# Attention of a decoder trunk: value products per duo of heads, and the causal mask added by VectorE

## What was changed

The unit is dropped. Each duo gets its own value products, 128 columns wide, four steps after its scores, so that three times as many instructions do the same products. The transposes come three steps after the scores in place of two, and the transposed probabilities have three places that turn round per duo. ScalarE copies the transposed head 0 at the start of its step, ahead of the exponents. TensorE's causal mask products are gone; VectorE adds the mask to the last 128 columns of both heads in the bank, and waits for that before the maximum.

```diff
-        TURN_LAG, PIECE_LAG = 2, 1
+        TURN_LAG, VALUE_LAG, PT_PLACES = 3, 4, 3
...
-        def pt_place(att, unit, e):
-            u, pitch = att["units"][unit], att["pitch"]
-            at = pitch * (2 * (unit % 2) + e)
-            return att["pt"][:, at:at + u["chunks"] * u["cols"]].rearrange("p (c x) -> p c x", x=u["cols"])
+        def pt_place(att, u, e):
+            at = 1024 * (u["nth"] % PT_PLACES) + 512 * e
+            return att["pt"][:, at:at + u["n"]].rearrange("p (c x) -> p c x", x=P)
...
         def pe_att(pe, att, sm, before=no_prep):
...
-                for n, c0, c1 in pieces[k] if k < len(pieces) else ():
-                    u = units[n]
-                    if c0 == 0:
-                        pe.wait_ge(*after(sm, "pt_act", u["last_duo"] + 1))
-                        pe.wait_ge(*after(sm, "pt_dve", u["last_duo"] + 1))
...
-                    for c in range(c0, c1):
+                v = k - VALUE_LAG
+                if 0 <= v < len(duos) and duos[v]["block"] is None:
+                    u = duos[v]
+                    pe.wait_ge(*after(sm, "pt_act", v + 1))
+                    pe.wait_ge(*after(sm, "pt_dve", v + 1))
...
+                    cols = slice(u["pos"] * P, (u["pos"] + 1) * P)
+                    chunks = u["n"] // P
+                    for c in range(chunks):
                         for e in range(2):
-                            mm = nc.tensor.matmul(ps[HD * e:HD * e + HD, u["out"] % 2, 0:u["cols"]], u["v"](c, e),
-                                                  pt_place(att, n, e)[:, c, :],
...
+                            mm = nc.tensor.matmul(ps[HD * e:HD * e + HD, u["out"] % 2, cols], u["v"](c, e), pt_place(att, u, e)[:, c, :],
+                                                  start=u["opens"] and c == 0, stop=u["last"] and c == chunks - 1,
+                                                  skip_group_check=True)
+                    mm.then_inc(sm["summed"], 1)
...
         def act_att(act, att, sm, before):
...
+                v = k - TURN_LAG
+                if 0 <= v < len(duos):
+                    att_copy(act, 0, att, sm, v)
                 if k < len(duos):
...
-                v = k - TURN_LAG
-                if 0 <= v < len(duos):
-                    att_copy(act, 0, att, sm, v)
...
         def dve_att(dve, att, sm, before):
...
                     else:
+                        if u.get("causal"):
+                            last = ps[:, 2 + 2 * (k % 2):4 + 2 * (k % 2), u["n"] - P:u["n"]]
+                            chained(nc.vector.tensor_tensor(last, last, strided(cst[:, C_CAUS + 384:C_CAUS + 385], (0, 2), (1, P)), ALU.add))
                         nc.vector.reduce_max(stat[:, r:r + 2], duo_banks(k, u["n"]), AX, negate=True).then_inc(sm["max_ready"], 1)
...
         def tile_duo(p, i, br, r):
...
-                            yield ps[:, bank + e, 0:n], a[half], b[half], x == 0, False
-                    for e in range(2):
-                        yield ps[:, bank + e, n - P:n], ident_r, caus_r, False, True
+                            yield ps[:, bank + e, 0:n], a[half], b[half], x == 0, x == 2
```

More of the change, by code:

```diff
@@ L1314, in att_totals @@
         def att_totals(att):
-            n, units, outs = len(att["duos"]), len(att["units"]), len(att["outs"])
+            n, outs = len(att["duos"]), len(att["outs"])
             return {"scored": n, "max_ready": n, "exp_done": 2 * n, "weight": n, "normed": 2 * n, "turned": 2 * n,
[L1317 to L1341, removed]
-        def pt_place(att, unit, e):
-            u, pitch = att["units"][unit], att["pitch"]
-            at = pitch * (2 * (unit % 2) + e)
-            return att["pt"][:, at:at + u["chunks"] * u["cols"]].rearrange("p (c x) -> p c x", x=u["cols"])
+                    "pt_act": n, "pt_dve": n, "summed": sum(u["block"] is None for u in att["duos"]), "hi": outs, "lo": outs}
+        def pt_place(att, u, e):
+            at = 1024 * (u["nth"] % PT_PLACES) + 512 * e
+            return att["pt"][:, at:at + u["n"]].rearrange("p (c x) -> p c x", x=P)
         def duo_banks(k, n):
@@ L1355, in pe_att @@
         def pe_att(pe, att, sm, before=no_prep):
-            duos, units, pieces = att["duos"], att["units"], att["pieces"]
-            for k in range(max(len(duos) + TURN_LAG, len(pieces))):
+            duos = att["duos"]
+            for k in range(len(duos) + VALUE_LAG):
                 before(pe, k)
@@ L1376, in pe_att @@
                         mm.then_inc(sm["turned"], 1)
-                for n, c0, c1 in pieces[k] if k < len(pieces) else ():
-                    u = units[n]
-                    if c0 == 0:
-                        pe.wait_ge(*after(sm, "pt_act", u["last_duo"] + 1))
-                        pe.wait_ge(*after(sm, "pt_dve", u["last_duo"] + 1))
-                        if u["first"] and u["out"] >= 2:
-                            pe.wait_ge(*after(sm, "lo", u["out"] - 1))
-                        if u["block"] is not None:
-                            for out, lhsT, rhs in u["block"](u["out"] % 2):
-                                nc.tensor.matmul(out, lhsT, rhs, start=True, stop=False, skip_group_check=True)
-                    for c in range(c0, c1):
-                        for e in range(2):
-                            mm = nc.tensor.matmul(ps[HD * e:HD * e + HD, u["out"] % 2, 0:u["cols"]], u["v"](c, e),
-                                                  pt_place(att, n, e)[:, c, :],
[L1391 to L1394, removed]
@@ new lines, in pe_att @@
+                v = k - VALUE_LAG
[3 more added lines that the diff above has]
+                    pe.wait_ge(*after(sm, "pt_dve", v + 1))
+                    if u["first"]:
+                        if u["out"] >= 2:
+                            pe.wait_ge(*after(sm, "lo", u["out"] - 1))
+                        for out, lhsT, rhs in u["blocks"](u["out"] % 2):
+                            nc.tensor.matmul(out, lhsT, rhs, start=True, stop=False, skip_group_check=True)
+                    cols = slice(u["pos"] * P, (u["pos"] + 1) * P)
+                    chunks = u["n"] // P
+                    for c in range(chunks):
+                        for e in range(2):
+                            mm = nc.tensor.matmul(ps[HD * e:HD * e + HD, u["out"] % 2, cols], u["v"](c, e), pt_place(att, u, e)[:, c, :],
+                                                  start=u["opens"] and c == 0, stop=u["last"] and c == chunks - 1,
+                                                  skip_group_check=True)
+                    mm.then_inc(sm["summed"], 1)
@@ L1402, in att_copy @@
             dst = att["ptc"][u["block"]][:, e, :, :] if u["block"] is not None else \
-                pt_place(att, u["unit"], e)[:, :, u["pos"] * P:(u["pos"] + 1) * P]
+                pt_place(att, u, e)
             src = ps[:, 6 + e, 0:u["n"]].rearrange("p (c x) -> p c x", x=P)
@@ L1411, in act_att @@
             duos, outs, done = att["duos"], att["outs"], 0
-            for k in range(len(att["pieces"]) + 2):
+            for k in range(len(duos) + VALUE_LAG + 1):
                 before(act, k)
+                v = k - TURN_LAG
+                if 0 <= v < len(duos):
+                    att_copy(act, 0, att, sm, v)
                 if k < len(duos):
@@ L1425, in act_att @@
                                                  accum_out=stat[:, 8 + r + e:9 + r + e]).then_inc(sm["exp_done"], 1)
-                v = k - TURN_LAG
-                if 0 <= v < len(duos):
-                    att_copy(act, 0, att, sm, v)
-                while done < len(outs) and att["units"][outs[done]["unit"]]["done_at"] < k:
+                while done < len(outs) and outs[done]["duo"] < k - VALUE_LAG:
                     x = outs[done]
-                    act.wait_ge(*after(sm, "summed", x["unit"] + 1))
+                    act.wait_ge(*after(sm, "summed", duos[x["duo"]]["nth"] + 1))
                     src = ps[:, done % 2, 0:x["cols"]]
@@ L1442, in dve_att @@
             duos, outs, done = att["duos"], att["outs"], 0
-            for k in range(len(att["pieces"]) + 3):
+            for k in range(len(duos) + VALUE_LAG + 2):
                 before(dve, k)
@@ L1474, in dve_att @@
                     att_copy(dve, 1, att, sm, v)
-                while done < len(outs) and att["units"][outs[done]["unit"]]["done_at"] < k - 1:
+                while done < len(outs) and outs[done]["duo"] < k - VALUE_LAG - 1:
                     x = outs[done]
@@ L1673, in mem_att @@
         def mem_att(qt, kt, rows):
-            duos, units, outs = [], [], []
+            duos, outs = [], []
             for tt in range(2):
@@ L1681, in scores @@
                             yield ps[:, bank + e, 0:MEM], qt[half, tt, i * P:(i + 1) * P], kt[half, tt, :], True, True
[L1683 to L1687, removed]
+                    duos.append({"block": None, "prepared": 0, "scores": scores, "n": MEM, "gate": None, "nth": len(duos), "pos": i,
```

(41 more changed lines are left out.)

## What the kernel has to compute

```python
def masked_softmax(s, mask):
    s = jnp.where(mask, s, NEG)
    return jnp.where(mask, jax.nn.softmax(s, axis=-1), 0.0)
...
    s_sel = jnp.einsum('bqgrd,bgqkd->bgrqk', qg, sel[..., 0, :]).astype(jnp.float32) * scale
    p_sel = masked_softmax(s_sel, m_sel)
    o_sel = jnp.einsum('bgrqk,bgqkd->bqgrd', p_sel.astype(dt), sel[..., 1, :])
...
    s_win = jnp.einsum('bqgrd,bkgd->bgrqk', qg, win_kv[:, :, 0]).astype(jnp.float32) * scale
    p_win = masked_softmax(s_win, m_win)
    o_win = jnp.einsum('bgrqk,bkgd->bqgrd', p_win.astype(dt), win_kv[:, :, 1])
    o = g[..., 0, :] * o_cmp + g[..., 1, :] * o_sel + g[..., 2, :] * o_win
...
def mem_attend(q, mem_kv):
    s = jnp.einsum('bthd,bmhd->bhtm', q, mem_kv[:, :, 0]).astype(jnp.float32) * (MEM_HEAD_DIM ** -0.5)
    p = jax.nn.softmax(s, axis=-1).astype(q.dtype)
    return jnp.einsum('bhtm,bmhd->bthd', p, mem_kv[:, :, 1])
```

## Baseline

| | |
|---|---|
| measured, median of 3 | 1843.62 us |
| profiled execution, its own time | 1834.3 us |
| its span | 1832.5 us |
| TensorE busy | 1695.9 us (93%) |
| TensorE weight loads | 1522.6 us (83%) |
| VectorE busy | 791.9 us (43%) |
| ScalarE busy | 692.3 us (38%) |
| GpSimd busy | 451.0 us (25%) |
| granted clock of TensorE, mean | 0.965 |

### Profiler output for the unedited kernel

One profiled execution on the slowest core, in us unless ns is written; L12 is line 12 of the kernel. 1 busy time (PEld: TensorE's weight loads), 2 busy tenths in 40 slices (PEclk: granted clock), 3 DMA queues, 4 the chain that ended last, 5 costly groups with the idle time before them and its releaser, 6 DMA issues.

```text
span 1832.5 us, 30792 instructions
## 1 busy us (share of the span) xinstructions
PE 1695.9 (93%) x12600; PEld 1522.6 (83%) x12600; DVE 791.9 (43%) x1295; ACT 692.3 (38%) x1327; POOL 451.0 (25%) x508
## 2 busy tenths in 40 slices
PE   2998997898999999999999899889889999999997
PEld 2787996597999999999999655555569899999996
DVE  2798325537222223245212378554544622223225
ACT  3786333325321233224223355445543532133212
POOL 0000132547110011244114101143436510011214
PEclk9999998999999999999999899789899999999998
DMA  7432521622333223322312746200012233322321
GB/s 222 161 129 82 196 91 48 207 70 61 100 92 86 76 92 92 88 74 94 106 51 82 193 197 237 53 1 1 1 47 69 70 92 93 92 72 89 92 69 50
DMA packets 149329, 174.84 MB, mean 95 GB/s; under 512 B 6300, under 2 KB 141608, under 8 KB 146504
## 3 DMA queue, kind: packets, MB, share of 16 engines
q1 hardware_dynamic: 138488, 112.19, 20.6%
q0 software_dynamic: 8656, 60.11, 9.2%
q10 hardware_dynamic: 2080, 1.05, 0.3%
HBM read 166.61 MB, written 15.05 MB: 99 GB/s over the span
## 4 chain that ended last, share of the span: by engine, by line
PE 80%; DVE 11%; ACT 4%; issue 2%; POOL 1%; DMA 1%; SPq 0%; DVEq 0%; ACTq 0%; POOLq 0%; PEldq 0%
PE ps L336 44%; PE ps L317 12%; PE ps L497 4%; PE ps L1009 4%; PE ps L1366 3%; PE ps L1389 2%; DVE resid L614 2%; PE ps L1375 2%; PE ps L965 2%; PE ps L2506 1%; PE ps L2458 1%; DVE w_lo L302 1%; DVE stat L1458 1%; DVE xc_lo L994 1%; DVE rstd L463 1%
## 5 line engine op out<-in xcount | busy, mean ns | idle before, releaser
L336 PE MATMUL ps<-x_hi,w_hi 128*128 128x272 f32 x1248 | 360.0, 288 | 12.2 <-DVEq L252 6.7
L336 PE MATMUL ps<-x_hi,w_lo 128*128 128x272 f32 x1248 | 359.1, 288 | 0.0
L336 PE MATMUL ps<-x_lo,w_hi 128*128 128x272 f32 x1248 | 358.4, 287 | 0.0
L302 DVE TENSOR_TENSOR w_lo<-w_raw,w_hi 128x2048 fp32r<-128x2048 f32 (+1 forms) x94 | 216.8, 2307 | 205.7 <-ACT w_hi L297 205.5
L336 PE MATMUL ps<-h_lo,w_hi 128*128 128x272 f32 x896 | 258.2, 288 | 0.0
L336 PE MATMUL ps<-h_hi,w_hi 128*128 128x272 f32 x896 | 257.8, 288 | 0.0
L336 PE MATMUL ps<-h_hi,w_lo 128*128 128x272 f32 x896 | 257.2, 287 | 0.0
L336 PEld LDWEIGHTS ps<-x_hi,w_hi 128*128 128x128 f32 x1248 | 235.1, 188 | 15.6 <-DVEq L252 9.0
L297 ACT ACTIVATE w_hi<-w_raw 128x2048 fp32r<-128x2048 f32 (+1 forms) x94 | 177.6, 1890 | 162.6 <-PE ps L336 159.2
L336 PEld LDWEIGHTS ps<-x_hi,w_lo 128*128 128x128 f32 x1248 | 235.4, 189 | 0.0
L336 PEld LDWEIGHTS ps<-x_lo,w_hi 128*128 128x128 f32 x1248 | 235.3, 189 | 0.0
(11 more groups left out here) (408 smaller groups left out, 3266.2 us busy)
## 6 DMA issues: line engine op xcount, KB each, us to landing
w_raw<-in_w_up SPq DMA_DIRECT2D x32, 1024.0 KB, 5.4
w_raw<-in_w_down SPq DMA_DIRECT2D x32, 1024.0 KB, 5.6
out_win_s<-in_cache_win_kv SPq DMA_DIRECT2D x8, 1016.0 KB, 15.6
w_raw<-in_w_in_a SPq DMA_DIRECT2D x7, 1024.0 KB, 5.3
w_raw<-in_w_kv_shared SPq DMA_DIRECT2D x6, 1024.0 KB, 5.0
arena<-in_cache_win_kv POOLq DMA_DIRECT2D x5, 1024.0 KB, 10.5
w_raw<-in_w_mem_kv SPq DMA_DIRECT2D x4, 1024.0 KB, 5.8
w_raw<-in_w_out_a SPq DMA_DIRECT2D x4, 1024.0 KB, 5.1
```

The source lines that it names most:

```text
L302: nc.vector.tensor_tensor(w_lo[:, par, 0:n], w_raw[:, par, 0:n], w_hi[:, par, 0:n].bitcast(F32), ALU.subtract).then_inc(split_ready, 1)
L336: mm = nc.tensor.matmul(ps[:, bank + half, 0:HALF], lhsT, rhs, start=k == 0 and x == 0, stop=k == nk - 1 and x == 2)
```

## A guess before measuring

The prediction took the attention to be close to bound by TensorE. Its terms summed to -14 + 4 - 10 = -20 us, from 1843.6 to about 1824 us, range 1808 to 1844.

## On the chip

Run time went down by 1.4%.

The changed kernel takes 1816.21 us (median of 4 runs, 1815.37 to 1822.8), against 1842.51 us before, measured beside it (4 runs, 1835.53 to 1846.99). The ratio is 0.9856, with a 95% interval of 0.983 to 0.9882: about 26 us faster. The profiled executions differ by less, 1832.5 to 1814.1 us of span, because the one of before is faster than every other run of that kernel. Its granted clock was 0.965; the 28 runs of before that stand beside the experiments had 0.952 to 0.965, and their times go with the clock, from 1838.4 us at 0.965 to 1858.6 us at 0.953. The traces therefore explain 18.4 us, and the rest is spread between executions.

What follows compares the result with a forecast made beforehand.

Steps and rivals of the forecast that it cites:

- The failed term: the mask: Attention of the second layer and memory attention: 96 mask products leave TensorE, 21.8 us busy, 14 us taken as real.
- VectorE's 20 us for the additions: Same attention: adding the mask costs VectorE 48 times some 0.42 us, 20 us, mostly hidden by two score banks.
- The undersized term: the waits: Transposes' waits for ScalarE's copies (12.8 us) and GpSimd's normalising (15.1 us): longer lag and earlier copies save about 10 us.
- The right term: the short products: Value products: 480 instructions of 128 columns replace 160 of 384; two heads overlap, about 70 ns each, +4 us.
- The rival: Value products of the two heads don't overlap: 137 ns each, +32 us, total 1858 us; slower overall had chance 0.10.
- The short tiles at the end: End of the attention: short tiles may be bound by VectorE and give a little back; no size given.
- The clock: TensorE's granted clock, 0.92 in the first part: a denser TensorE may win a little; no size given.

## Looking back

### Why the prediction was right, and which of its terms were not

**The outcome.** Faster by about 20 us was forecast, 1824 us in a range of 1808 to 1844; the kernel takes 1816.2 us, 26 us less than before. The place was right too: in the traces the attention of the second layer fell from 179.2 to 156.9 us, more than their whole difference of 18.4 us. That the sum came so near is in part luck, as two of its terms were wrong in opposite ways.

**The main cause** is the new order on ScalarE together with the longer lag, by which TensorE's transposes hardly wait any more for the engines behind it. Copying ahead of the exponents and transposing three steps behind the scores, put alone into the kernel before, make it 1821.2 us against 1843.7, a ratio of 0.9879 (0.9853 to 0.9905), and shorten that attention by 18.1 of the 22.3 us. The order by itself gave 11.7 us of time, the lag another 10.8. The order ended the transposes' wait for ScalarE's copies, 12.8 us before and 0.3 us with it, and TensorE's idle time in the attention fell from 20.6 to 10.0 us. With the lag, the weight loads' waits for GpSimd fell from 18.3 to 3.9 us; but TensorE's idle time fell by only 1 us more, and the rest of that step is shorter busy time. That the two edits gain is shown; that the lag gains by the waits alone is not.

**The failed term: the mask.** The prediction took 14 us for the mask products that leave TensorE, its largest term, from their 21.8 us of busy time. With the mask put back on TensorE in the changed kernel the attention lasted 4.0 us longer, not 14: busy time grew by 9.1 us and idle time fell by 5.1. In the kernel before, moving the mask alone gained nothing (ratio 1.0009, 0.9979 to 1.004): the addition of some 430 ns lies between the scores and the maximum, the transposes' wait for GpSimd rose from 15.1 to 31.1 us, and TensorE's idle time from 20.6 to 32.7 us. VectorE's 20 us for the additions were forecast right (20.6 us), but they were hidden only with the longer lag and the new order. Busy time taken off the busiest engine was counted as time saved, without a look at what its next instruction then waits for.

**The undersized term: the waits.** About 10 us was forecast for the longer lag and the earlier copies. They brought 18 us of the attention. TensorE was idle for 20.6 us of it before (179.2 - 158.6), and for 9.0 us with the two edits alone (161.1 - 152.1); its busy time fell too, by 6.6 us, with the same 1056 instructions. So the idle time seen in the trace was no upper limit to what the two edits could gain. Part of the shorter busy time may be the clock: it all lies where the clock stood at its lower level, which lasted 40.9 us of the attention before and 34.2 us with the two edits. The mistake here and the one on the mask went opposite ways and about cancelled: -14 + 4 - 10 = -20 was forecast, and -4 - 0.2 - 18.1 = -22.3 measured.

**The right term: the short products.** It was forecast that the products of the two heads, which write different halves of a bank, overlap, at about 70 ns per instruction, so that 480 of them cost about 4 us more than 160 long ones. They do: eight of them (line 1366 after) take 0.59 us from their start to the start of the next scores (line 1341), 74 ns each. Eight products of the same size that all go to one half (line 1762 before) take 1.01 us from their start to the next line's, 126 ns each, 137 by busy time. The granted clock was 1.00 at both places.

```profile
1326.19 0.66 PE L1366 MATMUL ps<-walt,arena 128*64 128x128 f32 x8
1326.78 0.33 PE L1341 MATMUL ps<-q_k_hi 64*128 64x128 f32 x2
```

```profile
322.47 1.09 PE L1762 MATMUL ps<-arena 128*64 128x128 f32 x8
323.48 0.30 PE L1764 MATMUL ps<-arena 32*64 32x32 f32 x2
```

The single records of the first eight start in pairs, 7 ns apart within a pair and 0.11 us from pair to pair; those of the other eight start one by one, 0.11 us apart.

The busy time of the value products rose from 33.6 to 38.3 us, as forecast. In the length of the attention it didn't show: with order and lag already changed, going from long to short products changed it by 0.2 us, while busy time rose by 3.8 us and idle time fell by 4.0. The Trainium skill's page "TensorEngine Tiling (Array Packing)", under "Key Properties", says that different tiles can load weights and multiply in parallel; the products that start 7 ns apart agree.

**The rival** was that the short products don't overlap and the kernel takes 1858 us. The 74 ns rule it out. The short tiles at the end were said to be perhaps bound by VectorE; TensorE was busy for 44.7 of the last 45.0 us of the attention, so they were not.

**The clock**, it was said, may win a little with a denser TensorE. In this pair of traces it did not: its mean in the attention was 0.89 before and 0.88 after. But the trace of before has 0.965 over its whole execution, as high as any run of that kernel. The granted clock of whole executions was 0.952 to 0.965 in 28 other runs of before (mean 0.959) and 0.960 to 0.963 in the four of the changed kernel (mean 0.962), so a few of the 26 us may be the clock.

**The pieces hang together.** With only the copies put back behind the exponents, the changed kernel took 1848.6 us (ratio 1.002, 0.9995 to 1.0045) and the attention 192.5 us. At a lag of three the exponents wait for the transposes of the same step, as the probabilities have three places, so a copy behind the exponents holds up the next transposes: 23.0 us of waits for either. With only the lag put back to two, the changed kernel took 1826.4 us and the attention 174.8 us; TensorE's idle time grew by 2.3 us and its busy time by 15.6 us, with the same instructions at a clock of 0.82 in place of 0.88. ScalarE does its instructions in the order in which they are written, and what stands behind a waiting exponent waits too. The Trainium skill's page "TensorE: Matmul & The Clock Gate", under "Architectural detail: the array is 16× 32×32, not 1× 128×128", calls the queues of ScalarE and VectorE strictly first in, first out; the trace with the copies put back agrees, with a copy of 0.60 us that started only when both exponents were through, 1.34 us after the start of the first of them, though the transposes that it copies had ended before.

What stays open: whether the mask's move would pay 4 us as well with long products, and what the longer lag does alone in the kernel before, with the old order; neither was run. The mask's step rests on one trace of either kernel, as the intervals of the times overlap. The runs whose transposes wait longest also have the lower granted clock (0.80 to 0.83 against 0.88); what the clock costs there, and whether the waits lower it, was not separated.

### What to carry to other kernels

Before counting busy time of the leading engine as time saved, read what its next instruction waits for: here the mask's work taken off TensorE gained nothing until the waits were gone. In a pipeline over several in-order engines, put first in each step what frees a bank for the leading engine, and what waits for a new result behind it. Lag, number of buffers and order belong together: with three buffers and the old order, the changed kernel lost its whole gain in spite of the longer lag (1848.6 us).

### What was not expected of the hardware

With the same instructions, TensorE's busy time in the attention fell from 158.6 to 152.1 us when only order and lag changed, at the same mean clock of 0.89. All of it lies where the clock stood at its lower level (0.50): TensorE was busy there for 34.9 of 40.9 us before and for 28.4 of 34.2 us with the two edits, and for 123.7 us at the full clock in both. Equal means over stretches of unequal length hid that. How much of the 6.6 us is slower products, and how much is waiting that the records count as busy, can't be told from these traces. The three kernels whose transposes waited longest for GpSimd had a granted clock of 0.80 to 0.83 in the attention (31.1, 27.4 and 19.7 us of the largest such wait), the five others, with 15.1 us or less, 0.87 to 0.89. The two go together here; which brings which was not tested.
